# Modulation tiles of one layer moved from the expert stage to earlier and later stages, and six row buffers instead of four

### What does this kernel compute?

```python
for l in range(2):
    mod_x = cond_x @ w_mod[l] + b_mod[l]
    mod_c = cond_c @ w_mod[l] + b_mod[l]
    sh1, sc1, g1, sh2, sc2, g2 = split(mod, 6)        # for x and for c
    h = modulate(rms_norm(x, norm1_g[l]), sh1, sc1)
    iv, zf, zb, q, g, cg, bg, hv = split(h @ w_in[l])
    y = concat(recurrence(q, iv, zf, zb) * silu(g), gated_conv(cg, bg, hv)) @ w_out[l]
    x = x + g1 * y
    h = modulate(rms_norm(x, norm2_g[l]), sh2, sc2)
    idx, gate = top16 of product keys of (h @ wq)      # 8 heads x 16 of 16384 experts a token
    x = x + g2 * sum_e gate_e * gelu(u[idx_e] . h) * v[idx_e]
# then two layers of FFN, retention and latent attention on x (the second block)
```

### What does the change do?

Layer 2's 12 modulation tiles leave layer 1's expert stage but for one (tile 7). Tiles 0 to 6 are read by GpSimd's own DMAs, in halves of 1 MB, beside steps 1 to 19 of layer 1's seven `w_in` tiles: VectorE multiplies each of 8 chunks (128x512) with a column of the condition for each stream and sums them, and TensorE sums over the partitions with a 128x128 by 128x1 product for each 128 columns. Tiles 8 to 11 go beside layer 2's recurrence. The first ring of u buffers in layer 1's expert stage has six slots, not four; the last two groups of v rows are asked for one group sooner. Some small tiles are dropped or moved to make room.

```diff
+class Ahead:
+    TILES = 7
+    BANK = 7
+    FIRST, LAST = 1, 19
+    HALF = KD // 2
...
+    def gpsimd(self, pool):
+        m = self.m
+        w = m.dram["w_mod"]
+        words = self.HALF * 512
+        for h in range(2 * self.TILES):
+            tile = self.layer * Modulation.COUNT + h // 2
+            if h >= 2:
+                pool.wait_ge(m.ahead_used.sem, h - 1)
+            pool.dma_start(self.weights[:, self.HALF * (h % 2):self.HALF * (h % 2 + 1), :].rearrange("p k n -> p (k n)"),
+                           w[tile * P:(tile + 1) * P, (h % 2) * words:(h % 2 + 1) * words]).then_inc(m.ahead_in[h % 2].sem, 16)
+
+    def vector(self, dve, j, n):
+        m, A, at = self.m, self.A, 4 * j + n
+        for p in range(self.until(at - 1), self.until(at)):
+            tile, k = divmod(p, KD)
+            half = p // self.HALF
+            if k % self.HALF == 0:
+                dve.wait_ge(m.ahead_in[half % 2].sem, 16 * (half // 2 + 1))
+            if k == 0 and tile >= 2:
+                dve.wait_ge(m.ahead_summed.sem, tile - 1)
+            for s in range(2):
+                c = A.cond[:, 2 * k + s:2 * k + s + 1]
+                if k == 0:
+                    dve.tensor_scalar(self.acc(tile, s), self.weights[:, k, :], c, None, ALU.mult)
+                else:
+                    dve.scalar_tensor_tensor(self.acc(tile, s), self.weights[:, k, :], c, self.acc(tile, s), ALU.mult, ALU.add)
+            if k % self.HALF == self.HALF - 1:
+                dve.drain().then_inc(m.ahead_used.sem, 1)
+            else:
                 dve.drain()
...
+        if at == self.LAST + 1:
+            dve.wait_ge(m.ahead_summed.sem, self.TILES)
+            dve.tensor_copy(A.next, A.ps[:, self.BANK, 0:2 * 4 * self.TILES])
+        self.gates.vector(dve, j, n)
+
+    def tensor(self, pe, j, n):
+        m, A, at = self.m, self.A, 4 * j + n
+        for tile in range(self.made(at - 1), self.made(at)):
+            pe.wait_ge(m.ahead_used.sem, 2 * tile + 2)
+            for c in range(Modulation.PER):
+                for s in range(2):
+                    col = 2 * (Modulation.PER * tile + c) + s
+                    mm = pe.matmul(A.ps[:, self.BANK, col:col + 1], self.acc(tile, s)[:, c * P:(c + 1) * P],
+                                   A.const[:, C_MEAN128:C_MEAN128 + 1], start=True, stop=True)
+            mm.then_inc(m.ahead_summed.sem, 1)
+        self.gates.tensor(pe, j, n)
...
 FIRST_MOD = 2 * D // 512
 GATE_MOD = 5 * D // 512
+NEXT_MOD = 4 * D // 512
+BESIDE_MOD = (((FIRST_MOD, FIRST_MOD + 3), (FIRST_MOD + 3, GATE_MOD)), (None, (NEXT_MOD, Modulation.COUNT)))
...
-                    project_stage(m, A, 7, split, cols, keep(z + rest), loop=False, beside=gates)
+                    ahead = Ahead(m, A, layer + 1, gates, Q, MIXC)
+                    project_stage(m, A, 7, split, cols, keep(z + rest), loop=False, beside=ahead, aside=ahead)
...
-                        first, count = FIRST_MOD + 3 * s, 3
-                        beside = Modulation(m, A, layer, inner, range(first, first + count), banks=(0, 1), spot=2) if layer == 0 else None
+                        beside = Modulation(m, A, layer, inner, range(*BESIDE_MOD[layer][s]), banks=(0, 1), spot=2)
...
-ROW_RINGS = (Rings(4, 6, 8), Rings(8, 8, 10))
+ROW_RINGS = (Rings(6, 6, 8), Rings(8, 8, 10))
...
-        return min(self.total, max(0, min(g - LAG + 1, self.v_slots // GROUP + CATCH_UP * (g - self.early + 1))))
+        behind = LAG if g < self.total - 2 else 1
+        return min(self.total, max(0, min(g - behind + 1, self.v_slots // GROUP + CATCH_UP * (g - self.early + 1))))
...
-                self.beside.vector(dve, 0, GATE_MOD)
+                self.beside.vector(dve)
+                Ahead.finish(dve, self.A, 1)
...
-        if self.beside is not None:
-            self.beside.vector(dve, GATE_MOD)
...
-            experts.beside = Modulation(m, A, layer + 1, ctx, range(Modulation.COUNT), banks=(0, 1), rows=rows)
+            experts.beside = Modulation(m, A, layer + 1, ctx, range(Ahead.TILES, NEXT_MOD), banks=(0, 1), rows=rows)
```

More of the change, by code:

```diff
@@ L240, with __init__ @@
 class Start:
-    def __init__(self, m, A):
-        self.m, self.A = m, A
+    def __init__(self, m, A, pos):
+        self.m, self.A, self.pos = m, A, pos
     def sync(self, sp):
@@ L255, in sync @@
         sp.dma_start(A.const[:, :], m.dram["const"]).then_inc(m.const_in.sem, 16)
-        sp.dma_start(A.pos[:, :], m.dram["pos"]).then_inc(m.const_in.sem, 16)
+        sp.dma_start(self.pos[:, :], m.dram["pos"]).then_inc(m.const_in.sem, 16)
         for s, name in enumerate(("ctx", "x")):
@@ L270, in vector @@
         m, A = self.m, self.A
-        dve.memset(A.ones[:, :], 1.0)
         dve.wait_ge(m.par_in.sem, 16)
@@ L336, in __init__ @@
         self.m, self.A = m, A
+        self.pos = m.sb(ctx, "pos", [P, T], I32)
         self.posf = m.sb(ctx, "posf", [P, T])
@@ L346, in vector @@
         C3 = float(2 * np.pi - C1 - C2)
-        dve.tensor_copy(self.posf[:, :], self.A.pos[:, :])
+        dve.tensor_copy(self.posf[:, :], self.pos[:, :])
         dve.drain()
@@ L465, in vector @@
         dve.drain()
[L466 to L470, removed]
-                dve.drain()
-                dve.tensor_tensor(out, out, bcast(g, 2, 2), ALU.mult)
-                dve.drain()
+        gains_of(dve, A, layer, n0, n1)
@@ new lines, in gains_of, with __init__, until, made @@
+def gains_of(dve, A, layer, n0, n1):
+    for n, (chunk, gain) in enumerate(((1, Q_NORM1), (4, Q_NORM2))):
+        if n0 <= chunk * KD < n1:
+            g = A.par[:, gain + layer * KD:gain + (layer + 1) * KD]
+            out = A.gain[:, n, :, :]
+            dve.tensor_scalar(out, A.mod[:, chunk * KD:(chunk + 1) * KD, :], 1.0, None, ALU.add)
+            dve.drain()
+            dve.tensor_tensor(out, out, bcast(g, 2, 2), ALU.mult)
+            dve.drain()
+class Ahead:
[3 more added lines that the diff above has]
+    HALF = KD // 2
+    def __init__(self, m, A, layer, gates, weights, sums):
+        self.m, self.A, self.layer, self.gates, self.weights, self.sums = m, A, layer, gates, weights, sums
+        self.pairs = self.TILES * KD
+    def until(self, at):
+        steps = self.LAST - self.FIRST + 1
+        return max(0, min(self.pairs, -(-self.pairs * (at - self.FIRST + 1) // steps)))
+    def made(self, at):
+        return self.until(at) // KD
+    def acc(self, tile, s):
+        return self.sums[:, 2 * (tile % 2) + s, :]
+    def gpsimd(self, pool):
[26 more added lines that the diff above has]
+            else:
+                dve.drain()
+        if at == self.LAST + 1:
[13 more added lines that the diff above has]
+        self.gates.tensor(pe, j, n)
+    def scalar(self, act, j, n):
+        if 4 * j + n == self.LAST:
+            act.wait_ge(self.m.ahead_used.sem, 2 * self.TILES)
+        self.gates.scalar(act, j, n)
+    @staticmethod
+    def finish(dve, A, layer):
+        n1 = Modulation.PER * Ahead.TILES
+        b = A.par[:, Q_BMOD + layer * 48:Q_BMOD + layer * 48 + n1]
+        dve.scalar_tensor_tensor(A.mod[:, 0:n1, :], A.next.rearrange("p (n s) -> p n s", s=2), float(P), bcast(b, 2, 2), ALU.mult, ALU.add)
+        dve.drain()
+        gains_of(dve, A, layer, 0, n1)
@@ L476 @@
 FIRST_MOD = 2 * D // 512
 GATE_MOD = 5 * D // 512
+NEXT_MOD = 4 * D // 512
+BESIDE_MOD = (((FIRST_MOD, FIRST_MOD + 3), (FIRST_MOD + 3, GATE_MOD)), (None, (NEXT_MOD, Modulation.COUNT)))
 def modulation_stage(m, A):
     with ExitStack() as ctx:
-        start = Start(m, A)
         angles = Angles(m, A, ctx)
+        start = Start(m, A, angles.pos)
         SQ = m.sb(ctx, "squares", [P, KD, 2 * T])
@@ L1581, in __init__ @@
         self.C = m.sb(ctx, "sums", [P, n, TOPK * TOPK])
-        self.C2 = m.sb(ctx, "sums_rest", [P, n, TOPK * TOPK])
         self.TV = m.sb(ctx, "top", [P, n, TOPK])
@@ L1676, in best_of_sums @@
         m, n = self.m, self.PIECE
-        V, IU, C, C2, TV, TP, AI, AF, EX = self.V, self.IU, self.C, self.C2, self.TV, self.TP, self.AI, self.AF, self.EX
-        eq = [b[:, :, :].rearrange("p h (k j) -> p (h k) j", j=TOPK) for b in (C, C2)]
-        eq4 = [b[:, :, :].rearrange("p h (k j) -> p h k j", j=TOPK) for b in (C, C2)]
+        V, IU, C, TV, TP, AI, AF, EX = self.V, self.IU, self.C, self.TV, self.TP, self.AI, self.AF, self.EX
+        C2 = self.S2[:, :, :].rearrange("p (h s) k -> p h (s k)", s=2)
+        eq = [b.rearrange("p h (k j) -> p (h k) j", j=TOPK) for b in (C[:, :, :], C2)]
+        eq4 = [b.rearrange("p h (k j) -> p h k j", j=TOPK) for b in (C[:, :, :], C2)]
         if i == 0:
@@ L3298, in program @@
         A.tmp8 = m.sb(early, "tmp", [P, 24])
-        A.ones = m.sb(early, "ones", [P, T])
-        A.pos = m.sb(early, "pos", [P, T], I32)
+        A.next = m.sb(early, "next_mod", [P, 2 * Modulation.PER * Ahead.TILES])[:, :]
         m.u_in = [Signal(m, f"u_in_{b}") for b in range(max(r.u for r in ROW_RINGS))]
@@ L3311, in program @@
         m.totals = Signal(m, "totals")
```

(6 more changed lines are left out.)

### Where does the old version spend its time?

How to read it: one execution, slowest core, us unless ns; L and a number is a source line. 1 busy time by engine, 2 the same in 40 slices (tenths; PEclk the granted TensorE clock), 3 DMA queues, 4 the chain that set the end, 5 groups by cost and what they waited for, 6 DMA issues and landing times. The chain is left out here.

```text
span 4226.0 us, 45271 instructions
## 1 busy us (share of the span) xinstructions
PE 3466.4 (82%) x15428; PEld 2257.2 (53%) x15428; DVE 2400.0 (57%) x5180; ACT 1346.5 (32%) x2779; POOL 1615.4 (38%) x1695
## 2 busy tenths in 40 slices
PE   7988878888877767777877676776789989999899
PEld 3865642333323323332577332222379879999699
DVE  3265555566656556664375655565556465655555
ACT  3264311111211111111364211111144554545543
POOL 0010456666666666666030566666600020000200
PEclk8999899899998988888998899888999999999999
DMA  5222489999999999999222899999944424544244
GB/s 197 87 94 90 146 326 405 387 396 412 409 382 388 361 358 362 370 358 364 95 108 90 317 375 362 367 366 358 368 170 173 154 82 172 182 164 178 82 172 146
DMA packets 246387, 1096.01 MB, mean 259 GB/s; under 512 B 27280, under 2 KB 30608, under 8 KB 227344
## 3 DMA queue, kind: packets, MB, share of 16 engines
q0 software_dynamic: 221184, 805.40, 49.1%
q1 hardware_dynamic: 24976, 287.73, 18.4%
HBM read 1091.97 MB, written 1.05 MB: 259 GB/s over the span
## 5 line engine op out<-in xcount | busy, mean ns | idle before, releaser
L2013 PE MATMUL ps<-v_rows,diagonal 128*128 128x512 f32 x3072 | 1534.7, 653 | 534.4 <-issue 262.2
L2013 PEld LDWEIGHTS ps<-v_rows,diagonal 128*128 128x128 f32 x3072 | 615.0, 208 | 1425.3 <-issue 1170.8
L1874 DVE CUSTOM_DVE_ANT_0 u_rows<-u_rows,ps 128x1024 f32<-128x1024 f32 x768 | 925.1, 1220 | 763.5 <-DMA u_rows<-in_u,experts 498.5
L1846 POOL DMA_INDIRECT v_rows<-in_v,experts x768 | 728.1, 948 | 518.4 <-issue 214.6
L1836 POOL DMA_INDIRECT u_rows<-in_u,experts x768 | 731.8, 953 | 364.0 <-issue 227.6
L1927 ACT ACTIVATE hidden<-hidden 128x2 f32<-128x2 f32 x384 | 77.8, 203 | 1752.2 <-issue 886.9
L3098 DVE TENSOR_TENSOR weights_low<-ring,weights_high 128x1024 fp32r<-128x1024 f32 (+2 forms) x344 | 397.0, 1162 | 386.3 <-ACT weights_high L3091 385.1
L2729 PE MATMUL ps<-h_high,weights_high 128*128 128x256 f32 x1664 | 486.7, 292 | 17.8 <-DVE h_low L2606 15.4
L2729 PE MATMUL ps<-h_low,weights_high 128*128 128x256 f32 x1664 | 473.8, 285 | 0.0
L2729 PE MATMUL ps<-h_high,weights_low 128*128 128x256 f32 x1664 | 473.5, 285 | 0.0
L3091 ACT ACTIVATE weights_high<-ring 128x1024 fp32r<-128x1024 f32 (+2 forms) x344 | 337.3, 989 | 145.7 <-PE ps L2729 82.9
(11 more groups left out here) (365 smaller groups left out, 4384.2 us busy)
## 6 DMA issues: line engine op xcount, KB each, us to landing
ring<-in_ffn_gu SPq DMA_DIRECT2D x44, 2048.0 KB
ring<-in_w_in SPq DMA_DIRECT2D x26, 2048.0 KB
ring<-in_w_mod SPq DMA_DIRECT2D x24, 2048.0 KB
ring<-in_ffn_down SPq DMA_DIRECT2D x32, 1408.0 KB
ring<-in_peer_wq SPq DMA_DIRECT2D x8, 2048.0 KB
u_rows<-in_u,experts POOLq DMA_INDIRECT x768
v_rows<-in_v,experts POOLq DMA_INDIRECT x768
ring<-in_w_out SPq DMA_DIRECT2D x4, 2048.0 KB
```

Source lines behind the costliest of these rows:

```text
L1846: pool.indirect_dma_start(self.VROWS[n % self.v_slots][:, :], None, m.dram["v"], bass.IndirectOffsetOnAxis(ap=self.IDX[:, n:n + 1], axis=0 ...
L1874: dve.tensor_tensor_reduce(rows[:, :], rows[:, :], self.rows(), 1.0, 0.0, ALU.mult, ALU.add, self.HID[:, t % 2, s + r:s + r + 1])
L2013: mm = pe.matmul(self.A.ps[:, self.Y_BANK + half, :], self.DIAG[:, (g % DIAGONALS) * GROUP + r, :], rows[:, half * 512:(half + 1) * 512], ...
```

### How long did it take before?

| what | value |
|---|---|
| median time of 3 runs | 4216.62 us (4214.71 to 4218.61) |
| time of the profiled execution | 4227.81 us |
| its span | 4226.0 us |
| busy PE / PEld / DVE / ACT / POOL | 82% / 53% / 57% / 32% / 38% |
| DMA | 1096.01 MB, mean 259 GB/s |
| row gathers (software queue) | 805.40 MB, 49.1% of 16 engines' span |
| mean granted TensorE clock | 0.923 |

### What was predicted before the run?

It took TensorE to bound w_in, waits for u rows to slow the query product, and the gathers' own rate to hold the dots. Gains of 19 us against costs of 19 us, leaning to gain: 4213 us, range 4186 to 4236.

### Faster or slower?

The kernel needs nearly the same time, 0.24% more.

The changed kernel takes 4229.3 us (median of 16 runs, 4224.07 to 4237.85) against 4220.11 us before (median of 17, 4211.01 to 4235.54). The ratio is 1.0024, 95% interval 1.0015 to 1.0032: slower by 0.24%, some 10 us. The profiled execution took 4233.85 us, its span is 4232.3 us.

The account below looks back on a forecast made before the run.

Parts of the forecast that it names:

- One-column products in w_in: Layer 1's w_in: 56 fp32 products of one column on TensorE's path, estimated 0.2 us each, cost 11 us.
- Stalls in w_in: Layer 1's w_in: VectorE needs about 5.3 us of each 5.4 us step and halves must land in time, cost 3 us.
- Four tiles beside layer 2's recurrence: Layer 2's recurrence, a level taking 4.5 us: cost put at 5 us, since TensorE idles there.
- Tiles leaving the expert stage: Layer 1's expert stage: gathers run at their own rate, so 11 tiles fewer gain 5 us, not some 57 us.
- Six u buffers: Query product of the expert stage: three groups under way instead of two, 11 of VectorE's 20 idle us back.
- Earlier v rows: End of the expert stage: last v rows asked for sooner and a shorter end, gain 3 us in both layers.
- the strongest way to a slower kernel: Layer 1's w_in: VectorE or the halves set the pace and hold TensorE up by 20 us more, giving 4235 us.

### Why was the prediction wrong?

The forecast was 4213 us, leaning to a small gain, on 19 us of gains against 19 us of costs. The kernel went from 4220.11 to 4229.3 us, 0.24% slower. Both sums were too small: in the two profiles the gains named came to 34.6 us and the costs named to 36.3 us. With 4.4 us in layer 2's dots, which the forecast had not named, the costs lead by 6 us.

**The main cause** is the work put into layer 1's `w_in`, where TensorE was already full (20.00 us of 20 at full clock, 120 to 140 us, before the change). The seven `w_in` tiles went from 155.0 to 181.0 us. With that work alone undone, and its tiles back in the expert stage, the kernel is 0.2% faster than before the change (ratio 0.9980) instead of 0.24% slower.

- *One-column products in w_in, forecast 11 us.* Right in size: 7 batches of 8 products take 1.70 us each, 11.9 us, 0.21 us a product. The 0.2 us of the forecast had no row behind it.
- *Stalls in w_in, forecast 3 us. This step failed: beyond the products the stage grew by 14.1 us.* The cost was looked for in VectorE's load and in the landing of the halves. Neither set the pace: with TensorE's sums made one step later, VectorE as loaded and the same DMAs, TensorE is busy 20.00 of 20 us at full clock (100 to 200 us). The cost is in the order of work. TensorE came to its batch 0.5 to 1.8 us before VectorE's sum was drained (5.1 us in all), and after each of the five batches that had waited the granted clock fell from 2.4 to 1.2 GHz for about 3.4 us, in which wide products start 0.43 us apart instead of 0.23, some 8 us in all. Moving the sums one step later took away the waits and all five falls, and gave back 14.4 us in this stage and 0.30% of the whole. Why the clock falls is open beyond that: with the tiles beside the recurrence taken away the same five batches waited, and after one of them, with 0.50 us of wait, the clock did not fall.
- *Four tiles beside layer 2's recurrence, forecast 5 us.* Mis-sized: 10.3 us. That TensorE idled there was true, but up to 2.4 us a level, and half a tile's product takes 3.5 us. A level went from 4.45 to 5.82 us. With the tiles back in the expert stage the recurrence takes 37.0 us instead of 47.9. The trace before had the room of a level, and the length of such a product too, 3.60 us beside layer 1's recurrence: the idle time of a level should have been held against one product, not the stage's idle time against four tiles.
- *Tiles leaving the expert stage, forecast 5 us.* The direction was right: the gathers run hardly slower for the tiles beside them, and 0.8 to 1.3 us a tile is a sixth to a quarter of the 5.1 us that 2 MB take at 408 GB/s. The size was too small: 11 tiles fewer gave 1450.1 instead of 1464.3 us from the last query product to the last dot, 14 us, in one execution each on one chip; worked out from the medians of the same two kernels it is 9 us. Of 1450 us that is 1% or less, and the busy times of the dots in windows of 200 us, from which the 5 us were read, differ by up to 4% among themselves (82.20 to 85.57 us).
- *Six u buffers, forecast 11 us.* The mechanism was right: the query product became 8.7 us shorter, as VectorE's waits for u rows fell from 21.5 to 7.1 us. Some 2.5 dots of head start come on top, about 7 us by an estimate. With only the six buffers and the earlier v rows (and the small tiles that the change dropped or moved) the kernel took 0.46% less than before, ratio 0.9954: the moved modulation tiles cost all of this and 0.24% more.
- *Earlier v rows, forecast 3 us for both layers together.* Too small by half: 3.3 us in layer 1 and 3.8 in layer 2, 7.1 us, in the changed kernel's profile; between 1.7 and 3.8 us a layer in the others.

The terms measured in the two profiles come to +1.7 us: 26.0 + 10.3 - 8.7 - 18.8 - 3.3 - 3.8. With +4.4 us in layer 2's u dots that makes 6.1 us, and the two profiled executions (4227.81 and 4233.85 us) differ by 6.0; the medians differ by 9.2. Nothing of the change touches layer 2's dots but their last groups. The kernels with parts of the change undone spread there from 741.7 to 743.5 us, also the one with only the buffers and the earlier v rows, so whether the change has a part in it stays open. As the strongest way to a slower kernel the prediction had named that VectorE's load or the landing of the 1 MB halves sets the pace in `w_in`, 20 us more. The stage and the direction were right, the mechanism wasn't.

The clock fits what the Trainium skill says in "TensorE: Matmul & The Clock Gate", section "What's actually happening": the array's clock has a low and a high state that follow how busy it has been. By the same page (section "Wait — 56ns, not 53.3ns?") 512 columns start 427 ns apart in the low state and 216 ns in the high one; the trace has 0.43 us, which agrees, and 0.227 us, a little more. The gathers fit "DMA: Bandwidth & Descriptors", section "Queues, rings and completion order", by which each DMA engine takes packets in turn from all queues that have work: here ring loads beside the gathers raised DMA from 363 to 408 GB/s and cost the gathers about 1%. That the turn-taking is the reason was not tested.

### What carries over to other kernels?

- Where TensorE is full at full clock, small work on it costs its own time, and it can cost a stretch at the low clock too if TensorE has to wait ahead of it. Consume what another engine makes one step later than it is due; in this kernel that one line was worth 13 us.
- "The engine idles in this stage" is no room yet. Take the idle time of one step of the chain, and hold the added piece against it: 3.5 us into 2.4 us made TensorE the bound of each level.
- Test the parts of a change one by one. Here the buffers and the earlier v rows gave 0.46%, and the moved tiles cost all of it and more.

### What did the runs show of the hardware?

- After a wait of TensorE of 0.50 to 1.79 us with 1.7 to 1.8 us of one-column products behind it the granted clock halved within about 3 us, in the midst of dense products, in 9 of 10 cases (5 of 5 in the changed kernel, 4 of 5 with the tiles beside the recurrence taken away); the exception had waited 0.50 us. The same products without a wait ahead were never followed by it (2 of 2 and 2 of 2 batches in these kernels, 7 of 7 with the sums one step later).
- The load of a 2 MB tile by the ring beside saturated gathers cost them some 0.8 to 1.3 us, not the 5.1 us of its bytes at 408 GB/s: the gathers alone hold the DMA engines 0.94 to 0.95 busy at 363 GB/s, both together 1.01 at 408.
- VectorE's sums of 128x512 from two sources took 0.75 us each in pairs one behind the other (98 took 69.2 us). With them and the 1 MB loads beside it, TensorE stayed busy 20.00 of 20 us once its own part came a step later.
